# Hybrid decoder layer: dealing a head's projection products 5, 5 and 6 over its three slots instead of 4, 4 and 8

**Profile.** One profiled execution on the slowest core, in us unless ns is written; L12 is line 12 of the kernel. 1 busy time (PEld: TensorE's weight loads), 2 busy tenths in 40 slices (PEclk: granted clock), 3 DMA queues, 4 the chain that ended last, 5 costly groups with the idle time before them and its releaser, 6 DMA issues.

```text
span 2292.9 us, 63307 instructions; the slowest of 8 cores (2257.1 to 2292.9 us)
## 1 busy us (share of the span) xinstructions
PE 2034.3 (89%) x20370; PEld 1383.3 (60%) x20370; DVE 1240.6 (54%) x3115; ACT 1466.1 (64%) x1813; POOL 596.7 (26%) x991
## 2 busy tenths in 40 slices
PE   5778888958899999999999999999999987759999
PEld 3443333327677777777777777777777765534444
DVE  4667777765455555556556555556656553431211
ACT  3767777751566787777777777777777777750000
POOL 5532112113322323323323332333323321210000
PEclk9889998768888999999999999999999999989999
DMA  8323212020200200200020020020000003116664
GB/s 174 118 77 50 41 31 40 21 37 7 20 8 8 26 7 9 26 7 9 8 25 9 8 25 9 8 27 8 8 8 8 8 18 72 36 65 209 223 231 171
DMA packets 112417, 108.90 MB, mean 47 GB/s; under 512 B 55107, under 2 KB 97516, under 8 KB 112108
## 3 DMA queue, kind: packets, MB, share of 16 engines
q1 hardware_dynamic: 56252, 72.87, 10.5%
q0 software_dynamic: 51248, 15.21, 6.8%
q10 hardware_dynamic: 4608, 16.78, 1.8%
HBM read 86.47 MB, written 33.57 MB: 52 GB/s over the span
## 4 chain that ended last, share of the span: by engine, by line
PE 69%; issue 11%; DVE 9%; ACT 7%; DMA 3%; POOL 1%; DVEq 1%; ACTq 0%; SPq 0%; POOLq 0%
PE ps L546 22%; PE ps L493 15%; PE ps L525 10%; PE ps L582 9%; PE ps L430 7%; ACT pt L676 4%; PE ps L475 2%; DMA mixc<-mixscr 2%; PE ps L424 1%; DVE accs L855 1%; PE ps L504 1%; DVE hh L779 1%; DVE gg L753 1%; ACT L633 1%; DVE ot L867 1%
## 5 line engine op out<-in xcount | busy, mean ns | idle before, releaser
L676 ACT ACTIVATE pt<-ps 128x1024 bf16<-128x1024 f32 (+1 forms) x1088 | 1024.3, 1003 | 279.8 <-PE ps L525 272.7
L546 PE MATMUL ps<-Vb,pt 128*128 128x129 bf16 x8448 | 587.6, 225 | 30.1 <-DVE pt L801 17.3
L546 PEld LDWEIGHTS ps<-Vb,pt 128*128 128x128 bf16 x8448 | 507.2, 100 | 135.0 <-issue 133.5
L493 PE MATMUL ps<-wh,xT 128*128 128x256 bf16 x4096 | 542.9, 279 | 38.4 <-DVE qk L831 18.8
L493 PEld LDWEIGHTS ps<-wh,xT 128*128 128x128 bf16 x4096 | 385.6, 100 | 103.8 <-issue 59.2
L525 PE MATMUL ps<-qk 64*128 64x256 bf16 (+1 forms) x4352 | 361.3, 273 | 68.6 <-ACT pt L676 66.8
L525 PEld LDWEIGHTS ps<-qk 64*128 64x128 bf16 x4352 | 158.6, 95 | 207.6 <-issue 165.9
L430 PE MATMUL ps<-xT,wl 128*128 128x512 bf16 x1024 | 258.7, 408 | 4.0 <-DVE gg L753 2.7
L582 PE MATMUL ps<-wo,mixc 128*128 128x512 bf16 x1024 | 222.8, 381 | 14.5 <-DMA mixc<-mixscr 14.5
L987 POOL TENSOR_TENSOR zst<-zst,mh 128x8 f32<-128x8 f32 x128 | 213.9, 1671 | 27.2 <-POOL zst L983 26.9
L430 PEld LDWEIGHTS ps<-xT,wl 128*128 128x128 bf16 x1024 | 106.3, 104 | 143.5 <-issue 62.8
(11 more groups left out here) (87 smaller groups left out, 2004.9 us busy)
## 6 DMA issues: line engine op xcount, KB each, us to landing
xa<-x SPq DMA_DIRECT2D x32, 512.0 KB, 3.8
mixc<-mixscr SPq DMA_DIRECT2D x8, 2048.0 KB, 11.6
xres<-x SPq DMA_DIRECT2D x32, 512.0 KB, 5.4
out<-ores ACTq DMA_DIRECT2D x32, 512.0 KB, 5.4
mixscr<-ylb SPq DMA_DIRECT2D x64, 128.0 KB, 1.8
wh<-w_in POOLq DMA_DIRECT2D x32, 256.0 KB, 7.9
mixscr<-yat SPq DMA_DIRECT2D x128, 64.0 KB, 1.6
wl<-w_in POOLq DMA_DIRECT2D x16, 256.0 KB, 6.8
```

The lines of the kernel that those rows point to most:

```text
L493: m = pe.matmul(ps[:, bank, t * 256:(t + 1) * 256], xT[:, k, (2 * p + t) * 128:(2 * p + t + 1) * 128], wh[h % 2][:, k, w0:w0 + 256], start ...
L546: m = pe.matmul(ps[:, 4 + j, c * 129:c * 129 + 129], p_[:, c, o:o + 128], Vb[h % 2][:, 2 * ks + kbl, 0:129], start=(first and kbl == 0 and ...
L676: act.activation(out=pt[g % NPT][:, :, 0:w], in_=ps[:, b:b + 2, 0:w], func=AF.Exp).then_inc(s_exp, 1)
```

**Timings so far.**

| | before |
|---|---|
| time, median of 3 runs | 2274.6 us |
| the profiled execution's own time | 2294.68 us |
| its span, slowest core (5) | 2292.9 us |
| spans of the 8 cores | 2257.1 to 2292.9 us |
| PE (TensorE matmuls) busy | 2034.3 us, 89% |
| ACT (ScalarE) busy | 1466.1 us, 64% |
| DVE (VectorE) busy | 1240.6 us, 54% |
| POOL (GpSimd) busy | 596.7 us, 26% |
| matmuls of the projections (line 493) | 4096, 542.9 us |
| matmuls of the scores (line 525) | 4352, 361.3 us |
| matmuls of the weighted sums (line 546) | 8448, 587.6 us |
| exponentials (line 676) | 1088, 1024.3 us |

**Task.**

```python
h = rms_norm(x, norm_gain)                      # x: (8, 4096, 1024) f32
z = einsum("bsd,de->bse", h, w_in)              # 6144 columns: lru x, lru gate, q, k, v, attention gate
# group A: causal convolution, RG-LRU recurrence, times silu(gate)
# group B, 8 heads, queries in blocks, causal:
q, k = rms_norm(zq), rms_norm(zk)               # per head two components of 64
p1 = softmax(q1 @ k1.T / 8 + bias); p2 = softmax(q2 @ k2.T / 8 + bias)
att = rms_norm((p1 - lam * p2) @ v) * (1 - lam_init) * silu(g_att)
x = x + concat(y_lru, att) @ w_out
```

**Modification.** The table that deals a projection's 16 products to three successive slots gets other cuts. It is used for A (slots 0, 1 and 2 of a group) and for B (slots 4, 5 and 6).

```diff
-A_CUT = [(0, 4), (4, 8), (8, 16)]
+A_CUT = [(0, 5), (5, 10), (10, 16)]
```

**Estimate beforehand.** TensorE was taken to set the pace from 600 to 1800 us. Longer waits for ScalarE, 10 us after VectorE's share, less 2 us given back, made net +8 us on 2274.6: about 2282 us, range 2272 to 2294.

**Effect.** Slower: a run takes 0.68% more time than it did.

The kernel with the deal 5, 5 and 6 takes 2290.88 us (median of 4 runs, 2287.33 to 2292.59) against 2274.69 us before (4 runs): ratio 1.0068, 95% interval [1.0053, 1.0083], that is slower by 12 to 19 us. Timed runs in which one die had a lower clock are left out throughout; in the others the mean granted clock of TensorE was 0.962 with the change and 0.964 to 0.965 before.

A forecast was written before the change was run, and what follows sets the result against it.

The forecast's parts named there:

- The forecast of slower: Whole kernel: about 2282 us, net +8 us on 2274.6; slower by over 0.2% was given chance 0.63.
- Two products are 0.22 us: TensorE, second and fourth pairs: scores stand behind two more products, 0.22 us, since eight take 0.89 us.
- Where the waits grow: Pairs without weighted sums, those seen second or fourth: the next pair's wait for ScalarE grows 0.22 us, about 95 times.
- The share that VectorE's backlog swallows: Waits for VectorE's factors after those for ScalarE absorb part: 0.22 us kept for a third, a quarter for the rest, 10 us.
- the 21 us that I had called the most: Upper limit on the longer waits for ScalarE: 95 waits at 0.22 us each.
- What the longer pairs give back: Longer first and third pairs shorten 9 waits of the next weighted sums on the sums' copy, about 2 us.
- The way to the other side: VectorE swallows nearly all the delay, longer first and third pairs remove further small waits: about 2269 us; faster by over 0.2%: 0.12.

**Why the prediction was right, and where its terms were off.**

The main cause of the slowdown: TensorE takes slots in pairs, scores first and fill last, and 5, 5, 6 makes the first pair's fill 10 products and the second's 6. The second pair's scores, and with them ScalarE's exponentials, start two products later, while the fill that covers them is two products shorter; where that pair has no weighted sums, TensorE stands in the third pair until ScalarE is done. The stretch with scores and projections grew from 1271.8 to 1284.3 us (12.5 us of a measured 12 to 19); with q and k's products alone dealt so it grew by 8.9 us, with v and the gate's alone by 2.3 us; and with exponentials of half length the deal cost 2.4 us. Of the 12.5 us these waits account for about two thirds. The rest goes with a lower granted clock: at the end of each head, where TensorE has no products to fill with and waits, the clock fell to 0.50 at 46 of 56 head ends, against 13 of 42 before.

- The forecast of slower, at 2282 us with up to 2294, held: 2290.88 us. The size was half of what came, +8 us against +15 to +16.
- Two products are 0.22 us: right. In the pair whose rows are shown, eight take 1082.38 - 1081.49 = 0.89 us before and six 1088.43 - 1087.76 = 0.67 us after. The Trainium skill, "TensorE: Matmul & The Clock Gate", section "Wait — 56ns, not 53.3ns?", gives N / 2.4 GHz plus about 2.5 ns from start to start at full clock, by estimate 109 ns for 256 columns; the trace agrees with 108 to 110 ns, median 109.
- Where the waits grow, behind the second pairs without weighted sums: right. Groups of four pairs that begin with such a second pair (61 of 118) lost 15.5 us on core 7; the 56 of them at full clock in both kernels lost 9.7 us, 0.17 us each. The other 57 gained 3.3 us.
- The share that VectorE's backlog swallows was mis-sized. I took 0.11 us a wait, 10 us in all. The steps of the first and third pairs outside the products grew by 5.9 + 13.9 = 19.8 us, of which 5.6 us stand in the six pairs with a lowered clock; 14.2 us are left, between my 10 and the 21 us that I had called the most. VectorE did give up 8.3 us of listed waits for its factors (17.1 to 8.8 us), but I had counted from the listed waits alone. The first scores of the third pair, not waiting in the rows I read, began to wait as well (0.18 us in one), and waits too short to be listed grew with them: from the transposes to the first scores 189 ns on average became 271 ns, 9.0 us over 110 third pairs.
- What the longer pairs give back was too small as well: I counted 2 us, and the second and fourth pairs' steps shrank by 1.3 + 4.9 = 6.2 us. The two misses cancel by luck: at full clock the sum is 14.2 - 6.2 = 8.0 us on core 7, just what I had forecast.
- A term was missing, the granted clock. The pairs in which it was lowered in either kernel hold 5.8 us of core 7's 13.7, and 2.8 to 5.8 us on the six cores compared. TensorE's waits just before were the same in both kernels at the one head end compared row by row, so why the clock fell more often with the change stays open. The timed runs show it too: a mean granted clock of 0.962 with the change against 0.964 to 0.965.
- The way to the other side, VectorE swallowing nearly all of the delay, didn't occur, though VectorE was close. With q and k's products dealt the other way round (3, 3 and 10) the waits for ScalarE fell from 44.5 to 35.5 us and the stretch still took 1273.8 us, since the waits for VectorE's factors rose from 17.1 to 29.4 us; with the factors then cut to half a tile it took 1263.5 us. VectorE's chain, ending just behind ScalarE's, swallowed that gain in full, and of the loss only about a third (14.2 of at most 21 us remained). I had let it swallow about half of the loss.
- 3 to 4 us of the timed medians' difference lie outside this stretch and are not explained; the other stages vary by more than that between cores.

**What to carry to other kernels.**

When an in-order engine takes work in groups, add up what each whole group gets, not each slot: 4, 4 and 8 was level per pair, 5, 5 and 6 is 10 and 6. Fill ahead of the instruction that starts another engine delays that engine, and fill behind it covers it, so moving k products across it delays that engine's start and shortens its cover by as much: two products, 0.22 us, cost 0.17 us a group here, since VectorE's chain swallowed part. And before a gain is promised from shortening the last wait, look which chain ends next; here VectorE's ended a fraction of a microsecond behind, so making the exponentials half as long took away 42 us of waits for them, brought 50 us of waits for VectorE's factors, and shortened the stretch by 6.9 us. Last, before two kernels' stretches are compared, compare the granted clock in them pair by pair: a place where TensorE waits a little can run at half clock in one kernel and at full clock in the other.

**What the runs showed that I had not expected.**

Listed waits understate a shift: they changed by 2.9 us in sum where the pairs at full clock changed by 7.8 us, and only the starts of the rows had it all. Within one profiled execution the stretch repeats to 0.6 us on all eight cores of one kernel (1280.4 to 1280.9 us with q and k's products alone dealt 5, 5 and 6) and falls on two values some 3 us apart in another: with halved exponentials and the deal 5, 5 and 6, the cores on which the clock was lowered at six head ends took 1263.9 to 1264.2 us, those with seven 1267.2 to 1267.4 us. And with all eight cores at work, TensorE busy 279.7 of 300 us from 900 to 1200 us on core 7, the granted clock in the kernel before was 1.00, the 2.4 GHz level.
